# MoE expert stage: expert weights staged as whole matrices, and the gate, up and down chunks in three runs

### What does this kernel compute?

```python
def expert_block(args):
    x_blk, e = args
    gu = x_blk @ w_gate_up[e] + b_gate_up[e]
    g = jnp.minimum(gu[:, :D_EXPERT], SWIGLU_LIMIT)
    u = jnp.clip(gu[:, D_EXPERT:], -SWIGLU_LIMIT, SWIGLU_LIMIT)
    act = (u + 1.0) * (g * jax.nn.sigmoid(SWIGLU_ALPHA * g))
    return act @ w_down[e] + b_down[e]
...
y = ys.reshape(-1, D)[dest].astype(f32) * gate_sorted[:, None]
out = jax.ops.segment_sum(y, token, num_segments=T)
```

### What was edited?

A slot now holds a whole matrix of 4 MB (gate, up or down), loaded in two halves by rows of the matrix, in rows of 4 KB where they were 2 KB. The chunk order is gate 0 to 3, up 0 to 3, down 0 to 3, and gate chunks get four buffers and four banks of PSUM (`p_gu`), which the up chunks use again. A matrix is reloaded when all four of its chunks are done. In items of 128 columns the two unsplit down chunks come ahead of the two split ones. In the loop over chunks, the activated half `activated_lo(j)` now follows the up chunk after its own, or the loop.

```diff
@@ -1541,12 +1541,17 @@
 
 def weights_of(a, e, q):
 
-    n = 512
+    r = slice(q % 2 * D // 2, (q % 2 + 1) * D // 2)
     if q < 4:
-        src = a.w_gate_up[0][bass.ds(e, 1), :, (q % 2) * D + (q // 2) * n:(q % 2) * D + (q // 2 + 1) * n]
+        src = a.w_gate_up[0][bass.ds(e, 1), r, q // 2 * D:(q // 2 + 1) * D]
     else:
-        src = a.w_down[0][bass.ds(e, 1), :, (q - 4) * n:(q - 3) * n]
+        src = a.w_down[0][bass.ds(e, 1), r, :]
     return src.rearrange("o (k p) n -> p (o k) n", p=P)
+
+
+def half_of(w_st, q):
+    h = KT // 2
+    return w_st[q // 2][:, q % 2 * h:(q % 2 + 1) * h, :]
 
 
...
@@ -1567,10 +1572,8 @@
     FREE = 2
 
     def slot(c):
-        return (c // 4) * 2 + c % 2 if c < NG else 4 + (c - NG) // 2
-
-    def part(c):
-        return (c // 2) % 2 if c < NG else c % 2
+        return c // NP
+
     with ExitStack() as ctx:
...
-        gate, up = ([at(f"{n}{i}", [P, 2, CHUNK], F32, (168 + 4 * q + 2 * i) * KIB) for i in range(2)]
-                    for q, n in enumerate(("gate", "up")))
+        gate, up = ([at(f"{n}{i}", [P, 2, CHUNK], F32, (o_ + 2 * i) * KIB) for i in range(b)]
+                    for n, b, o_ in (("gate", NP, 168), ("up", 2, 176)))
...
+        p_gu = p_g + p_u
...
@@ -1631,7 +1636,11 @@
             "down_hi_s", "down_lo_s", "down_peak_s", "act_s", "act_hi_s"))
 
         def staged(c):
-            return w_st[slot(c)][:, :, part(c) * CW:(part(c) + 1) * CW]
+            return w_st[slot(c)][:, :, c % NP * CW:(c % NP + 1) * CW]
+
+        def staged_sy(eng, c, n):
+            for h in range(2):
+                eng.wait_ge(w_in[2 * slot(c) + h], 16 * n)
 
         def blocks(w):
             return -(-w // P)
...
@@ -1645,8 +1654,8 @@
         def halves(w):
             return fast and w >= HALVES
 
-        def n_split(w):
-            return (NP if w > HALVES else NP // 2) if halves(w) else 0
+        def n_whole(w):
+            return (0 if w > HALVES else NP // 2) if halves(w) else NP
 
         def parts_of(w):
             return (a_hi, a_lo) if w > HALVES else (a_slim_hi, a_slim_lo)
...
                 def load_up(i, e_next):
-                    sp.wait_ge(lo_s, NG * i + 7)
-                    load(e_next, 2)
-                    sp.wait_ge(lo_s, NG * i + 8)
-                    load(e_next, 3)
+                    sp.wait_ge(lo_s, NG * i + NG)
+                    for q in range(2, 4):
+                        load(e_next, q)
 
                 def load_later(i):
                     e_later = expert(sp, i + 2)
-                    sp.wait_ge(lo_s, NG * i + NG + 3)
-                    load(e_later, 0)
-                    sp.wait_ge(lo_s, NG * i + NG + 4)
-                    load(e_later, 1)
-
-                def load_down(i, e_next, half):
-                    sp.wait_ge(down_lo_s, NP * i + 2 * half + 2)
-                    load(e_next, 4 + half)
+                    sp.wait_ge(lo_s, NG * i + NG + NP)
+                    for q in range(2):
+                        load(e_later, q)
+
+                def load_down(i, e_next):
...
                         with sp.Fori(0, n_wide) as i:
                             e_next = expert(sp, i + 1)
                             load_up(i, e_next)
-                            load_down(i, e_next, 0)
+                            load_down(i, e_next)
                             load_later(i)
-                            load_down(i, e_next, 1)
...
                     def silu(j):
-                        act.wait_ge(gate_s, FREE + NP * i + j + 1)
-                        act.activation(gate[j % 2][:, :, 0:w], gate[j % 2][:, :, 0:w], ACT.Silu, scale=ALPHA / S1
+                        act.wait_ge(gate_s, NP * i + j + 1)
+                        act.activation(gate[j][:, :, 0:w], gate[j][:, :, 0:w], ACT.Silu, scale=ALPHA / S1
                                        ).then_inc(silu_s, 1)
 
                     def y_bias(j):
                         if j == 0:
                             act.wait_ge(bias_s, i + 1)
                         act.wait_ge(d_mm, NP * i + j + 1)
-                        if fast and j % 2 == 1 and j >= n_split(w):
-                            act.sem_inc(down_lo_s, 2)
+                        if j == max(n_whole(w), 2) - 1:
                             if halves(w):
-                                act.sem_inc(down_hi_s, 2)
+                                act.wait_ge(down_lo_s, NP * i + NP)
+                            act.sem_inc(down_free_s, 1)
                         for h in range(2):
                             ins = act.activation(y_t[:, 2 * j + h, 0:w], p_d[j % 2][:, h, 0:w], ACT.Identity,
                                                  bias=bias[:, 16 + 2 * j + h:17 + 2 * j + h],
-                                                 scale=1.0 / SW / SA if j < n_split(w) else 1.0 / S2)
...
 
                     act.wait_ge(warm_s, i + 1)
                     act.activation(warm[:], warm[:], ACT.Silu).then_inc(warm_s, 1)
+                    if halves(w) and n_whole(w):
+                        act.sem_inc(down_hi_s, n_whole(w))
                     for c in range(NG):
-                        if c % 2 == 1:
-                            silu(c // 2)
+                        if 1 <= c <= NP:
+                            silu(c - 1)
                         if halves(w):
+                            cc = c + RI
                             if c >= RING - RI:
                                 act.wait_ge(gu_mm, NG * i + c - (RING - RI) + 1)
-                            if c + RI < NG + n_split(w):
-                                act.wait_ge(w_in[slot(c + RI)], 16 * (i + 1))
-                                split_hi(c + RI, ring(c + RI, w))
-                            if c % 2 == 1:
-                                activated_hi(c // 2)
+                            if cc < NG or cc >= NG + n_whole(w):
+                                staged_sy(act, cc, i + 1)
+                                split_hi(cc, ring(cc, w))
+                            if c > NP:
+                                activated_hi(c - NP - 1)
                         else:
                             act.wait_ge(gu_mm, NG * i + c + 1)
                             if fast:
                                 cc = c + RI
-                                act.wait_ge(w_in[slot(cc % NG)], 16 * (i + cc // NG + 1))
+                                staged_sy(act, cc % NG, i + cc // NG + 1)
                                 split_hi(cc % NG, ring(cc, w))
                         if c < 2:
                             y_part(i, 2 + c, NB)
+                    if halves(w):
+                        activated_hi(NP - 1)
                     for g in range(2):
...
         def _(dve):
-            def split_lo(k, c, r, first=False):
-
-                def largest():
-                    dve.tensor_reduce(peak[:, c:c + 1], w_hi[r][:, :, 0:1], AX.XY, ALU.max,
-                                      apply_absolute_value=True).then_inc(peak_s if c < NG else down_peak_s, 1)
+            def split_lo(k, c, r):
 
                 dve.wait_ge(hi_s if c < NG else down_hi_s, k)
-                if first:
-                    largest()
+                dve.tensor_reduce(peak[:, c:c + 1], w_hi[r][:, :, 0:1], AX.XY, ALU.max,
+                                  apply_absolute_value=True).then_inc(peak_s if c < NG else down_peak_s, 1)
                 dve.scalar_tensor_tensor(out=w_lo[r][:], in0=staged(c), scalar=SW, in1=w_hi[r][:],
                                          op0=ALU.mult, op1=ALU.subtract,
                                          accum_out=total[:, c:c + 1]).then_inc(lo_s if c < NG else down_lo_s, 1)
-                if not first:
-                    largest()
 
             def fold(k, wide):
 
                 dve.wait_ge(fold_s, 2 * k)
-                dve.wait_ge(peak_s, NG * k)
...
                     def clip_gate(j):
                         if j == 0:
                             dve.wait_ge(bias_s, i + 1)
-                        dve.wait_ge(gu_mm, NG * i + 2 * j + 1)
+                        dve.wait_ge(gu_mm, NG * i + j + 1)
                         for h in range(2):
-                            ins = dve.tensor_scalar(gate[j % 2][:, h, 0:w], p_g[j % 2][:, h, 0:w],
+                            ins = dve.tensor_scalar(gate[j][:, h, 0:w], p_gu[j][:, h, 0:w],
                                                     bias[:, 2 * j + h:2 * j + h + 1], S1 * LIMIT, ALU.add, ALU.min)
                         ins.then_inc(gate_s, 1)
 
                     def clip_up(j):
-                        dve.wait_ge(gu_mm, NG * i + 2 * j + 2)
+                        if j >= 2 and w > HALVES and halves(w):
+                            dve.wait_ge(a_s, NP * i + j - 1)
+                        dve.wait_ge(gu_mm, NG * i + NP + j + 1)
                         for h in range(2):
-                            ins = dve.tensor_scalar(up[j % 2][:, h, 0:w], p_u[j % 2][:, h, 0:w],
```

(110 more changed lines are left out.)

2 lines of the change are left out of this document (1 added, 1 removed).

### Where does the old version spend its time?

One profiled execution on the slowest core, in us unless ns is written; L12 is line 12 of the kernel. 1 busy time (PEld: TensorE's weight loads), 2 busy tenths in 40 slices (PEclk: granted clock), 3 DMA queues, 4 the chain that ended last, 5 costly groups with the idle time before them and its releaser, 6 DMA issues.

```text
span 1889.3 us, 53800 instructions
## 1 busy us (share of the span) xinstructions
PE 1805.9 (96%) x21790; PEld 1657.1 (88%) x21790; DVE 1402.4 (74%) x2678; ACT 1231.3 (65%) x1649; POOL 408.1 (22%) x304
## 2 busy tenths in 40 slices
PE   8999998988996999999999999999999999999996
PEld 7777765666875999999999999999999999999996
DVE  5553637775357888888888998999889877757755
ACT  6565327873113677777777788887877776656654
POOL 4000000001002111222112232232213224434433
PEclk9999999998987999999999999999999999999998
DMA  5211001004439788889999999999999999999994
GB/s 152 56 45 44 24 27 42 2 1 146 140 117 345 273 294 308 308 307 317 318 323 322 337 323 327 345 338 341 375 371 365 372 372 376 375 373 373 360 372 135
DMA packets 251409, 479.08 MB, mean 254 GB/s; under 512 B 17312, under 2 KB 38096, under 8 KB 251264
## 3 DMA queue, kind: packets, MB, share of 16 engines
q1 hardware_dynamic: 231040, 443.59, 64.6%
q0 software_dynamic: 20256, 33.94, 7.6%
HBM read 466.96 MB, written 47.19 MB: 272 GB/s over the span
## 4 chain that ended last, share of the span: by engine, by line
PE 50%; issue 7%; DVE 6%; ACT 4%; DMA 1%; SPq 0%; DVEq 0%; POOLq 0%; ACTq 0%; POOL 0%
PE E_p_d L2219 8%; PE E_p_g L2207 5%; PE E_p_g L2209 5%; PE E_p_g L2210 5%; PE E_p_u L2209 5%; PE E_p_u L2207 5%; PE E_p_u L2210 5%; PE E_p_d L2207 3%; PE E_p_d L2210 3%; PE E_p_d L2209 3%; DVE E_w_lo L1997 3%; PE E_p_t L2180 2%; PE E_p_t L2165 2%; ACT E_w_hi L1871 1%; DMA E_w_st<-in_w_down 1%
## 5 line engine op out<-in xcount | busy, mean ns | idle before, releaser
L1997 DVE SCALAR_TENSOR_TENSOR E_w_lo<-E_w_st,E_w_hi 128x2048 f16<-128x2048 f32 x336 | 767.1, 2283 | 29.9 <-ACT E_w_hi L1871 28.7
L1871 ACT ACTIVATE E_w_hi<-E_w_st 128x2048 f16<-128x2048 f32 x336 | 638.9, 1906 | 26.9 <-PEq L1326 24.3
L2207 PE MATMUL E_p_g<-E_x_hi,E_w_hi 128*128 128x128 f16 (+9 forms) x2048 | 368.5, 223 | 4.1 <-DVE E_w_lo L1997 4.1
L2209 PE MATMUL E_p_g<-E_x_lo,E_w_hi 128*128 128x128 f16 (+9 forms) x2048 | 368.4, 223 | 1.3 <-issue 1.3
L2207 PE MATMUL E_p_u<-E_x_hi,E_w_hi 128*128 128x128 f16 (+9 forms) x2048 | 367.0, 222 | 1.8 <-DVE E_w_lo L1997 1.8
L2210 PE MATMUL E_p_g<-E_x_hi,E_w_lo 128*128 128x128 f16 (+9 forms) x2048 | 368.4, 223 | 0.0
L2210 PE MATMUL E_p_u<-E_x_hi,E_w_lo 128*128 128x128 f16 (+9 forms) x2048 | 366.9, 222 | 0.1
L2209 PE MATMUL E_p_u<-E_x_lo,E_w_hi 128*128 128x128 f16 (+9 forms) x2048 | 366.9, 222 | 0.0
L1806 POOL DMA_INDIRECT out<-E_y_rows,E_idx_out x66 | 152.9, 2316 | 495.5 <-ACT E_y_rows L1889 474.6
L2207 PE MATMUL E_p_d<-E_a_hi,E_w_hi 128*128 128x160 f16 (+6 forms) x1024 | 211.6, 232 | 6.2 <-ACT E_y_t L1923 3.0
L2209 PE MATMUL E_p_d<-E_a_lo,E_w_hi 128*128 128x160 f16 (+6 forms) x1024 | 211.5, 232 | 0.0
(11 more groups left out here) (419 smaller groups left out, 3548.4 us busy)
## 6 DMA issues: line engine op xcount, KB each, us to landing
E_w_st<-in_w_gate_up SPq DMA_DIRECT2D x130, 2048.0 KB, 13.8
E_w_st<-in_w_down SPq DMA_DIRECT2D x64, 2048.0 KB, 18.5
A_w_st<-in_w_in SPq DMA_DIRECT2D x20, 512.0 KB, 3.9
A_x_rows<-in_x SPq DMA_DIRECT2D x8, 512.0 KB, 7.8
C_x_res<-in_x SPq DMA_DIRECT2D x8, 512.0 KB, 4.4
x_rows<-C_x SPq DMA_DIRECT2D x8, 512.0 KB, 5.1
out<-C_x SPq DMA_DIRECT2D x8, 512.0 KB, 5.9
h_rows<-C_h SPq DMA_DIRECT2D x8, 512.0 KB, 4.3
```

Of the source, the lines that this page charges most:

```text
L1871: act.activation(w_hi[r][:], staged(c), ACT.Copy, scale=SW).then_inc(hi_s if c < NG else down_hi_s, 1)
L1997: dve.scalar_tensor_tensor(out=w_lo[r][:], in0=staged(c), scalar=SW, in1=w_hi[r][:], op0=ALU.mult, op1=ALU.subtract, accum_out=total[:, c: ...
L2207: pe.matmul(o_, wh, hi[:, k, 0:w], start=h == 0 and k == 0, stop=False, skip_group_check=True)
L2209: pe.matmul(o_, wh, lo[:, k, 0:w], start=False, stop=False, skip_group_check=True)
```

### How long did it take before?

| | |
|---|---|
| time, median of 3 runs | 1889.01 us (1886.12 to 1889.41) |
| the profiled execution's own time | 1891.13 us |
| its span | 1889.3 us |
| TensorE (PE) busy | 1805.9 us, 96% |
| VectorE (DVE) busy | 1402.4 us, 74% |
| ScalarE (ACT) busy | 1231.3 us, 65% |
| loads of gate and up weights | 130 of 2048 KB, 13.8 us from issue to landing (median) |
| loads of down weights | 64 of 2048 KB, 18.5 us |
| items of more than 128, of 128, of fewer columns | 16, 6, 10 |

### Faster or slower?

Slower: a run takes 7.8% more time than it did.

The changed kernel takes 2033.42 us (median of 4 runs, 2028.57 to 2037.21) against 1887.57 us for the kernel before in the same runs: 1.078 times as long (95% interval 1.076 to 1.080), 146 us more. Its profiled execution took 2032.49 us, with a span of 2030.5 us.

What follows compares the result with a forecast made beforehand. The prediction took TensorE to bound the kernel where the change acts. From 1889 us it added 60 for stalls and 16 for clock dips and took off 5, giving 1960 us, range 1922 to 2005.

Steps and rivals of the forecast that it cites:

- The late low half in wide items: Items of more than 128 columns: TensorE stalls about 3.7 us for the third low half, 60 us over 16 items.
- The granted clock falls behind the waits: Behind the stalls of the 16 wide items, clock dips may add 1 us each, 16 us.
- Items under 128 columns "lose or gain under 5 us": Narrow items, below 128 columns: the new order changes their time by less than 5 us either way.
- Items of 128 columns wait for the unsplit product only: Down product in 128-column items: TensorE waits only for the unsplit product; no loss was put on them.
- Larger rows and fewer reload points have little to give back: Weight loads: waits of down matmuls for staged weights total 2.8 us, so at most 5 us gain was allowed.
- The prediction's strongest rival: Wide items: VectorE keeps up, transposes hide the stall, 4 KB rows end weight waits; about 1882 us; faster given 0.07.

### Why the prediction of 1960 us (1922 to 2005) was wrong in its size

The kernel became slower, and mainly for the reason given, but by 146 us and not by 71. **The main cause is the order in which VectorE makes the activation**: with the up chunks last, each low half is put off behind the next chunk in the wide items (more than 128 columns), and one more weight split stands ahead of the third part in the narrow ones (fewer than 128), so TensorE stands before the down product of all items but those of 128 columns. Making the low half before the next clip, with everything else as changed, took the time from 2033.4 to 1944.9 us; moving one weight split behind the third product in the narrow items took it on to 1911.9. Together that is 121 of the 146 us. By items, the loop is then still 25 us longer than before: 13.6 in the wide ones, which still wait a little (16.4 us against 2.9 before), 7.7 in the first narrow item, and the rest in other narrow items, less a small gain at 128 columns.

- *The late low half in wide items: right, slightly small.* It was put at 3.7 us a wait, 60 us in 16 items. The recorded waits rose from 2.9 to 75.0 us, 4.7 us each. In one run of the kernel before with only this lateness added, the time was 1967.1 us, 80 us more, so it needs no new staging.
- *The granted clock falls behind the waits: the mechanism right, the term far too small.* It was priced at 1 us an item, 16 us, from one stretch in which the clock had dipped once (0.98 of 100 us). But the clock fell behind every one of the 16 waits: low-clock time in the loop over items rose from 17.3 to 143.4 us. With discarded matmuls filling the waits it was 13.6 us and the time 1982.5 us, so the clock cost 51 us. In the profiled executions, which differ by 54 us, 38 lie in the wide items (802.7 to 764.5 us), 2.4 each, and 17 in the narrow ones.
- *Items under 128 columns "lose or gain under 5 us": the step that failed.* They lost 46 us, 29 of them even with the waits filled so that the clock held. No cost was worked out for them: the prediction does not follow VectorE's work in them through the new order. The same question as for the wide items (what stands ahead of the third part?) gives the answer from the trace before: six weight splits instead of five, at 2.28 us and a short reduction each, where TensorE had already waited 3.7 us in six of these items and had little slack. 112-column items took 38.2 us against 35.8, just one split; with one split moved they took 35.95. In the 96-column items the wait grew by 3.4 us, more than a split, and with one split moved it was still 2.1 us against 1.0; that rest has no shown cause.
- *Items of 128 columns wait for the unsplit product only: right.* They gained, 36.3 us against 36.8 in most.
- *Larger rows and fewer reload points have little to give back: right.* With rows of 2 KB the changed kernel took 2034.0 us against 2033.4. "DMA: Bandwidth & Descriptors" of the Trainium skill (Specifications) gives 512 B as the least transfer for line rate; 2 KB and 4 KB both lie above it, and these two times agree. What the prediction did not see is that whole-matrix reloads can cost: where the narrow items begin, ScalarE waits 7.8 us for gate weights, as it did not before, and that item stayed at 43.1 us when most others had come back. With all four weight splits of the narrow items behind their products it took 36.2 us (35.3 before the change), so here too the order on VectorE passes the delay on.
- *The prediction's strongest rival, that VectorE keeps up and the wait vanishes, at 1882 us*, did not come: in a 160-column item the wait is 4.49 us.

With all four splits of a narrow item behind its products the kernel took 1927.1 us, and every second item was 4 to 9 us longer than its neighbours. The trace shows why: the gate matrix is reloaded only after those splits, its load goes out right ahead of the down load, and the next item's down product starts 0.1 us after that down load has landed (22.8 us from issue, against 13.4 us in the item before).

What stays open: the reload points were not moved alone, so the share of the first narrow item's 7.7 us that is due to them is not shown, nor is the cause of the rest in the 96-column items.

### What carries over to other kernels?

When the order of chunks changes, write out for each class of items what each in-order engine must finish before the next engine's first wait is met, old and new: here one 2.3 us instruction moved ahead of that point cost 2.3 us in most 112-column items, as the engine that waits bounds the kernel. Price a new regular wait of TensorE twice, once as the wait and once for the matmuls that run at the lower clock behind it (here about 95 us and 51 us). A producer that only the next item needs can stand behind the one that this item waits for, as long as no reload hangs on it.

### What did the runs show of the hardware?

In the changed kernel each of the 16 wide items has a wait of TensorE of 3.9 to 6.0 us, and 15 of them 3.4 or 6.8 us at the lower clock with it (the first, where the loop starts, 13.4), with starts of 160-column matmuls 0.13 us apart instead of 0.07. Waits of 2.4 us left the clock at 1.00 in three of four 112-column items. In the run of the kernel before with the low half made late, seven waits of 3.3 us followed one another from item to item; behind four of them the clock fell for 3.4 us, behind three it did not. Loads of 2 MB in rows of 4 KB landed in 12.2 us (gate and up) and 9.2 us (down), medians from issue to landing; in rows of 2 KB in 12.7 and 9.5 us.
